# Query products in single k-steps between the experts, experts in groups of two, and the last tile finished in halves

### Which function is being tuned?

```python
def block(xb):
    q = (xb @ w_q).reshape(PEER_TOK_BLOCK, PEER_HEADS, 2, PEER_HALF)
    sc = jnp.einsum('thad,hakd->thak', q, sub_keys).astype(jnp.float32)
    s_top, i_top = lax.top_k(sc, PEER_TOPK)
...
    s_fin, pos = lax.top_k(cand_s, PEER_TOPK)
    idx = jnp.take_along_axis(cand_i, pos, axis=-1).reshape(PEER_TOK_BLOCK, E)
    g = jax.nn.softmax(s_fin, axis=-1).reshape(PEER_TOK_BLOCK, E)
    act = jax.nn.gelu(jnp.einsum('td,ted->te', xb, u_tab[idx]).astype(jnp.float32), approximate=False)
    return jnp.einsum('te,ted->td', (g * act).astype(xb.dtype), v_tab[idx])
```

### What was edited?

Five things change. The query product of a head is issued one k-step at a time, a step behind every second expert, from expert 3 of the tile before to expert 1 of the second tile (in unit 2, a step behind every expert); its two halves get two PSUM banks, and the copies of keys and queries and the key scores move with it. From unit 5 on, the experts are handled in groups of two in place of four; units 0 to 4 keep four, and the last unit has two fours and then 2, 2, 2, 1, 1. The top-k pieces stay at the ends of fours, and those of unit 5 and 6 are dealt out anew over units 3 and 4. In the last units the finishing of tiles 0 to 2 moves to earlier experts. The last tile is added, squared, scaled and stored in two halves of 512 columns, with the product by the gain ahead of the wait for the root.

```diff
@@ -56,10 +56,13 @@
 
 PH, PK, TOPK = 8, 128, 16
 PDK = 256
-NSLOTS, GROUP, NDIAG = 11, 4, 8
-GROUPS = ((0, 4), (4, 8), (8, 12), (12, 16))
-LAST_GROUPS = ((0, 4), (4, 8), (8, 12), (12, 14), (14, 15), (15, 16))
+NSLOTS, NDIAG = 11, 8
 UNITS = (T // P) * PH
+FOURS = ((0, 4), (4, 8), (8, 12), (12, 16))
+TWOS = tuple((e, e + 2) for e in range(0, 16, 2))
+LAST_GROUPS = ((0, 4), (4, 8), (8, 10), (10, 12), (12, 14), (14, 15), (15, 16))
+GROUPS_OF = [FOURS] * (NT + 1) + [TWOS] * (UNITS - NT - 2) + [LAST_GROUPS]
+GROUPS_BEFORE = [sum(len(g) for g in GROUPS_OF[:n]) for n in range(UNITS)]
 
 LAG_W = (NT - 1) * P
 M1W = 2 * NT * P - P
@@ -85,8 +88,9 @@
 
 TOPKS = [(((1, 0), (1, 1)), ((1, 2), (1, 3)), (), ()), (((2, 0), (2, 1)), ((2, 2), (2, 3)), (), ()),
          (((3, 0), (3, 1)), ((3, 2), (3, 3)), (), ()),
-         (((4, 0), (4, 1)), ((4, 2), (4, 3)), ((5, 0), (5, 1)), ((5, 2), (5, 3)))]
-TOPKS += [tuple(((n + 2, g),) for g in range(4)) for n in range(4, UNITS - 2)] + [((),) * 6] * 2
+         (((4, 0), (4, 1)), ((4, 2), (4, 3)), ((5, 0),), ((5, 1),)),
+         (((5, 2), (5, 3)), ((6, 0), (6, 1)), ((6, 2),), ((6, 3),))]
+TOPKS += [tuple(((n + 2, g),) for g in range(4)) for n in range(5, UNITS - 2)] + [((),) * 4] * 2
 
 
 def shape_constants():
@@ -411,10 +415,14 @@
             sp.wait_ge(s("q_proj"), 2 * h + 2 * NT)
             load(wq_t, packed(w_q, h + 1), "ld_wq")
             load(keys_t, keys[bass.ds(h + 1, 1)].rearrange("o k (a d) -> k (o a) d", a=2), "ld_wq")
-        for t in range(NT):
+        for t in range(NT - 1):
             sp.wait_ge(s("y_ready"), t + 1)
             load(out_v[:, t, :], acc[:, t, :], "stored")
-        sp.wait_ge(s("stored"), NT * 16)
+        for half in range(2):
+            cols = slice(half * 512, (half + 1) * 512)
+            sp.wait_ge(s("y_ready"), NT + half)
+            load(out_v[:, NT - 1, cols], acc[:, NT - 1, cols], "stored")
+        sp.wait_ge(s("stored"), (NT + 1) * 16)
 
 
     @block.tensor
@@ -765,25 +773,27 @@
         tile_scores(1)
 
 
-        def query_product(h, a):
+        def query_step(h, i):
+
+            a, k = divmod(i, KT)
+            if i == 0:
+                keys_of(h, 4)
+            elif i == KT:
+                pe.wait_ge(s("keys_copied"), h + 1)
+            mm = pe.matmul(ps[:, 5 - a, :], wq_t[:, k, a * P:(a + 1) * P], fT[:, k, :], start=(k == 0), stop=(k == KT - 1))
+            if k == KT - 1:
+                mm.then_inc(s("q_proj"), 1)
+
+        def key_scores(h, a):
 
             if a == 0:
-                keys_of(h, 4)
-            else:
-                pe.wait_ge(s("q_copied"), 2 * (h + NT - 1) + 1)
-            product(ps[:, 5, :], lambda k: wq_t[:, k, a * P:(a + 1) * P], lambda k: fT[:, k, :]).then_inc(s("q_proj"), 1)
-
-        def key_scores(h):
-
-            pe.wait_ge(s("topk_done"), NT * h)
-            for a in range(2):
-                pe.wait_ge(s("q_copied"), 2 * (h + NT - 1) + a + 1)
-                if a == 0:
-                    pe.wait_ge(s("keys_copied"), h + 1)
-                for t in range(NT):
-                    last = pe.matmul(ps[:, 6 + a, t * P:(t + 1) * P], pqT[:, a, t * P:(t + 1) * P], keysT[:, a, :],
-                                     start=True, stop=True)
-            last.then_inc(s("scored"), 1)
+                pe.wait_ge(s("topk_done"), NT * h)
+            pe.wait_ge(s("q_copied"), 2 * (h + NT - 1) + a + 1)
+            for t in range(NT):
+                last = pe.matmul(ps[:, 6 + a, t * P:(t + 1) * P], pqT[:, a, t * P:(t + 1) * P], keysT[:, a, :],
+                                 start=True, stop=True)
+            if a == 1:
+                last.then_inc(s("scored"), 1)
 
         def weighted_sum(n):
 
@@ -797,6 +807,8 @@
                     last = pe.matmul(ps[:, 2 * (n % 2) + half, :], diag[e % NDIAG],
                                      rows[:, D + half * 512:D + (half + 1) * 512],
                                      start=(e == 0), stop=(e == TOPK - 1))
+                    if (n, e, half) == (UNITS - 1, TOPK - 1, 0):
+                        last.then_inc(s("half_summed"), 1)
                 last.then_inc(s("slot_used"), 1)
                 if (n, e) == (0, 3):
                     mix(6, 3)
@@ -807,15 +819,15 @@
                     tile_queries(2 + n)
                     tile_scores(2 + n)
                 elif n == 2:
-                    if e in (7, 15):
-                        query_product(1, e // 15)
-                    if e == 15:
-                        key_scores(1)
-                elif 1 <= h < PH - 1:
-                    if t == 0 and e in (5, 11):
-                        query_product(h + 1, e // 6)
-                    elif t == 1 and e == 5:
-                        key_scores(h + 1)
+                    query_step(1, e)
+                    if e == TOPK - 1:
+                        key_scores(1, 0)
+                        key_scores(1, 1)
+                step = TOPK * ((n + 1) % NT) + e - 3
+                if n >= NT - 1 and (n + 1) // NT < PH - 1 and step in range(0, 4 * KT, 2):
+                    query_step((n + 1) // NT + 1, step // 2)
+                if 1 <= h < PH - 1 and t == 1 and e in (5, 11):
+                    key_scores(h + 1, e // 6)
 
         for n in range(UNITS):
             weighted_sum(n)
@@ -1107,15 +1119,13 @@
         copy_f(1)
         copy_q(1)
 
+        def copy_keys(h):
+            act.wait_ge(s("keys_turned"), h + 1)
+            do(keysT, ps[:, 4, 0:256].rearrange("p (a n) -> p a n", a=2)).then_inc(s("keys_copied"), 1)
+
         def copy_queries(h, a):
-            if a == 0:
-                act.wait_ge(s("keys_turned"), h + 1)
-                do(keysT, ps[:, 4, 0:256].rearrange("p (a n) -> p a n", a=2)).then_inc(s("keys_copied"), 1)
             act.wait_ge(s("q_proj"), 2 * (h + NT - 1) + a + 1)
-            do(pqT[:, a, :], ps[:, 5, :]).then_inc(s("q_copied"), 1)
-
-        def groups_of(n):
-            return GROUPS if n < UNITS - 1 else LAST_GROUPS
+            do(pqT[:, a, :], ps[:, 5 - a, :]).then_inc(s("q_copied"), 1)
 
         def square_sum(t):
 
@@ -1130,26 +1140,28 @@
             h, t, b = n // NT, n % NT, n % 2
             if n >= 1:
                 soft_exp(n)
-            for g, (first, end) in enumerate(groups_of(n)):
+            for g, (first, end) in enumerate(GROUPS_OF[n]):
                 four = slice(first, end)
                 act.wait_ge(s("dots_done"), TOPK * n + end)
                 do(gel[:, b, four], dots[:, b, four], ACT.Gelu).then_inc(s("gelu_done"), 1)
-                if (n, g) in ((2, 2), (3, 0)):
+                if (n, end) == (2, 8):
+                    copy_keys(1)
+                elif (n, end) in ((2, 16), (3, 4)):
                     copy_queries(1, n - 2)
-                elif 1 <= h < PH - 1 and t == 0 and g == 2:
-                    copy_queries(h + 1, 0)
-                elif 1 <= h < PH - 1 and t == 1 and g == 0:
-                    copy_queries(h + 1, 1)
-                act.wait_ge(s("w_ready"), TOPK // GROUP * n + g + 1)
+                elif n >= NT - 1 and t == NT - 1 and h + 2 < PH and end == 16:
+                    copy_keys(h + 2)
+                elif 1 <= h < PH - 1 and t < 2 and end == 12:
+                    copy_queries(h + 1, t)
+                act.wait_ge(s("w_ready"), GROUPS_BEFORE[n] + g + 1)
                 for e in range(first, end):
                     if TOPK * n + e >= NDIAG:
                         act.wait_ge(s("slot_used"), TOPK * n + e + 1 - NDIAG)
                     do(diag[e % NDIAG], ident, scale=wgt[:, b, e:e + 1]).then_inc(s("diag_ready"), 1)
-                if (n, g) in ((UNITS - 2, 2), (UNITS - 1, 0), (UNITS - 1, 2)):
-                    square_sum(2 * (n - (UNITS - 2)) - (1 if g == 0 else 0))
-                if (n, g) in ((0, 1), (1, 1)):
+                if (n, end) in ((UNITS - 2, 4), (UNITS - 2, 12), (UNITS - 1, 8)):
+                    square_sum(2 if n == UNITS - 1 else end // 12)
+                if (n, end) in ((0, 8), (1, 8)):
                     mix_square(6 + n)
-                if (n, g) in ((0, 2), (1, 2)):
+                if (n, end) in ((0, 12), (1, 12)):
                     x1_sum(2 + n)
                     copy_f(2 + n)
                     copy_q(2 + n)
@@ -1157,7 +1169,15 @@
         for n in range(UNITS):
             unit(n)
         do(csig[:, 0:1], eps_t, ACT.Sqrt)
-        square_sum(3)
+        for half in range(2):
+            cols = slice(half * 512, (half + 1) * 512)
+            act.wait_ge(s("acc_added"), UNITS + half)
+            do(square_b[:, cols], acc[:, NT - 1, cols], ACT.Square, accum_out=half_ss[:, half:half + 1])
+            act.drain()
+            if half == 0:
+                do(half_ms[:, 0:1], half_ss[:, 0:1], ACT.Identity, scale=1.0 / D, bias=eps_t)
+            else:
+                do(rms[:, NT - 1:NT], half_ss[:, 1:2], ACT.Sqrt, scale=1.0 / D, bias=half_ms[:, 0:1]).then_inc(s("y_rms"), 1)
 
 
     @block.vector
@@ -1544,7 +1564,7 @@
```

(47 more changed lines are left out.)

### What does the profiler show before the change?

The page is one execution under the profiler, slowest core; times in us unless marked ns, Lnnn a source line. Parts: engine busy times, 40 slices in busy tenths (PEclk is TensorE's granted clock), DMA queues, the critical chain, the costliest instruction groups (busy, mean ns, idle before and its releaser), DMA issues.

```text
span 2273.9 us, 23894 instructions
## 1 busy us (share of the span) xinstructions
PE 1988.5 (87%) x8169; PEld 1229.9 (54%) x8169; DVE 1368.7 (60%) x3078; ACT 601.7 (26%) x1435; POOL 826.2 (36%) x586
## 2 busy tenths in 40 slices
PE   5999989999989899989798897898887887887886
PEld 3888878888879897544343343343333333333332
DVE  4422135545547542776867767777767777767766
ACT  4211123333333311332222122222222221212223
POOL 0432223113114231444444444444444344454442
PEclk8999999999989999999899999999999998999999
DMA  7111121221212132699999999999999999999997
GB/s 305 56 56 56 47 93 68 81 111 65 75 56 75 61 113 107 269 393 401 390 399 422 421 421 421 414 407 421 414 420 421 403 422 422 381 412 421 421 422 298
DMA packets 87748, 628.85 MB, mean 277 GB/s; under 512 B 9857, under 2 KB 11745, under 8 KB 13537
## 3 DMA queue, kind: packets, MB, share of 16 engines
q0 software_dynamic: 73728, 536.90, 57.2%
q1 hardware_dynamic: 13920, 90.71, 10.6%
HBM read 625.48 MB, written 2.10 MB: 276 GB/s over the span
## 4 chain that ended last, share of the span: by engine, by line
PE 56%; DMA 27%; DVE 11%; ACT 2%; issue 2%; DVEq 1%; POOL 0%; SPq 0%; ACTq 0%
PE ps L797 15%; DMA region_ab<-in_peer_uv,wring 10%; DMA work<-in_peer_uv,wring 9%; PE ps L424 9%; PE ps L431 8%; PE ps L433 8%; PE ps L432 8%; DMA wring<-in_peer_uv,wring 5%; PE ps L743 2%; PE ps L579 2%; DMA region_u<-in_peer_uv,wring 2%; DVE region_ab L1551 1%; DVE work L1551 1%; DMA region_u<-in_w_mod 1%; PE ps L609 1%
## 5 line engine op out<-in xcount | busy, mean ns | idle before, releaser
L1620 POOL DMA_INDIRECT work<-in_peer_uv,wring x188 | 215.6, 1147 | 316.1 <-PE ps L797 242.1
L1620 POOL DMA_INDIRECT region_ab<-in_peer_uv,wring x186 | 221.1, 1188 | 264.0 <-PE ps L797 246.7
L1551 DVE CUSTOM_DVE_ANT_0 work<-work,region_z 128x1024 f32<-128x1024 f32 x188 | 227.8, 1225 | 116.9 <-DMA work<-in_peer_uv,wring 110.2
L1551 DVE CUSTOM_DVE_ANT_0 region_ab<-region_ab,region_z 128x1024 f32<-128x1024 f32 x186 | 225.3, 1225 | 112.6 <-DMA region_ab<-in_peer_uv,wring 105.8
L827 ACT ACTIVATE wring<-wring 128x4 f32<-128x4 f32 (+2 forms) x162 | 33.6, 207 | 707.6 <-DVE wring L1551 707.2
L797 PE MATMUL ps<-work,wring 128*128 128x512 f32 x380 | 186.8, 640 | 38.3 <-ACT wring L827 38.3
L797 PE MATMUL ps<-region_ab,tables 128*128 128x512 f32 x380 | 184.0, 631 | 34.8 <-ACT tables L827 34.7
L797 PE MATMUL ps<-work,tables 128*128 128x512 f32 x372 | 183.5, 640 | 35.2 <-ACT tables L827 35.2
L797 PE MATMUL ps<-region_ab,wring 128*128 128x512 f32 x364 | 176.5, 633 | 31.0 <-ACT wring L827 31.0
L431 PE MATMUL ps<-w_slots,u_hi 128*128 128x256 f32 (+1 forms) x416 | 144.9, 348 | 16.8 <-DVE w_slots L1229 8.3
L1620 POOL DMA_INDIRECT wring<-in_peer_uv,wring x92 | 109.4, 1189 | 128.2 <-PE ps L797 120.5
(11 more groups left out here) (249 smaller groups left out, 3956.6 us busy)
## 6 DMA issues: line engine op xcount, KB each, us to landing
region_z<-in_w_mod SPq DMA_DIRECT2D x16, 1024.0 KB, 4.9
wring<-in_w_ret SPq DMA_DIRECT2D x8, 1024.0 KB, 7.4
region_ab<-in_w_branch SPq DMA_DIRECT2D x8, 1024.0 KB, 4.9
wring<-in_w_q SPq DMA_DIRECT2D x8, 1024.0 KB, 6.4
region_z<-in_w_gate SPq DMA_DIRECT2D x7, 1024.0 KB, 4.8
wring<-in_w_diff SPq DMA_DIRECT2D x4, 1536.0 KB, 8.0
tables<-in_w_diff SPq DMA_DIRECT2D x4, 1536.0 KB, 7.8
wring<-in_w_mod SPq DMA_DIRECT2D x2, 2048.0 KB, 15.2
```

The costliest lines, as they stand in the source:

```text
L1551: dve.tensor_tensor_reduce(rows, rows, f_sb[:, t, :], 1.0, 0.0, ALU.mult, ALU.add, dots[:, b, e:e + 1]).then_inc(s("dots_done"), 1)
L1620: pool.indirect_dma_start(out=slot[i % NSLOTS], out_offset=None, in_=peer_uv[:, :], in_offset=bass.IndirectOffsetOnAxis(ap=idxs[:, n % NT, ...
```

### What were the times without the change?

| | before |
|---|---|
| time, median of 3 | 2278.21 us (2274.13 to 2279.79) |
| profiled execution: its time, its span | 2276.06 us, 2273.9 us |
| TensorE, VectorE, ScalarE, GpSimd busy | 87%, 60%, 26%, 36% |
| gathers of expert rows (software queue) | 73728 packets, 536.90 MB |
| chain that ended last | PE 56%, DMA 27%, VectorE 11%, ScalarE 2% |
| HBM and SBUF traffic in the last 23 of 40 slices, GB/s | 393 401 390 399 422 421 421 421 414 407 421 414 420 421 403 422 422 381 412 421 421 422 298 |

### What was predicted before the run?

The prediction took the expert stage to be bound by the transfers of the gathered rows. Its terms, 10 + 2 + 5 = 17 us, brought 2278 to about 2261 us, with a range of 2252 to 2271 us.

### Faster or slower?

New time over old: 0.9977, so close to no change.

The kernel with the change takes 2271.09 us (median of 15 runs, 2268.36 to 2278.73), the kernel before in the same comparison 2276.43 us (15 runs, 2271.96 to 2280.19). The ratio is 0.9977, with a 95% interval of 0.9969 to 0.9985: about 5.2 us faster, 0.23%. The profiled execution took 2271.1 us with a span of 2269.3 us.

A forecast was written before the change was run, and what follows sets the result against it.

The forecast's parts named there:

- the term of the dips: Expert stage: query products hold row slots, so four bandwidth dips lack 12.7 us; cutting them up returns some 10 us.
- The term for the first units: First units: cutting up the second head's query product there too gains 2 us more.
- The term for the tail: Last experts and closing work: TensorE starting earlier gains 2.5 us, closing in halves another 2.5 us.
- The way to the other side: All 27 units: extra VectorE-ScalarE rounds and lower TensorE clock cost 0.5 us each, about 2285 us; slower by over 0.3%: 0.05.

The follow-up runs named there:

- the tail alone: Kernel before plus only the last unit's smaller groups, the earlier closing of tiles 0 to 2 and the last tile in halves: 2271.24 us, ratio 0.9985.

### Why was the prediction wrong?

The prediction said 2261 us with 2252 to 2271, and 85% for faster by over 0.3%. Measured were 2271.09 us and 0.23% faster. Its direction held, its size was three times too large. That the time came out beside the upper end of the range is no support for the term of the dips, which gave nothing: that end lies where the 5.4 us found in the tail alone bring the kernel before (2276.43 - 5.4 = 2271.0 us).

**The main cause.** Filling the dips in the gathers' bandwidth gave no time, because the dips were not on the path. A gather of expert rows is spread over 16 parts and is complete when the last is in, and the last part already ran without gaps: from one gather to the next it takes 2.49 us (within 0.1 us), in the kernel before at 353 of the 384 gathers from 96 to 480, after at 357. Most of the other steps lie beside an 8 KB packet of instructions or just behind a load of the next query weights, which were issued at gathers 148, 212, 276 and 340. With the query products almost wholly left out of the kernel before, the 355 GB/s dip rose to 414 GB/s, the stretch from gather 96 to gather 480 took 983.5 us in place of 982.7, and the kernel took 0.9999 of its time (0.9989 to 1.0010). With the change's single query steps and groups of two but the old tail it took 1.0001 (0.9992 to 1.0010). What was gained lies in the tail: 5.4 us less behind the last landing.

**The step that failed** counted the bytes that four dips in GB/s lack as lost time, 12.7 us, and expected some 10 us of it back. It took the sum over all engines' transfers for the path. That the query products hold the slots and so make the dips was right. But in the 40 us that fell to 355 GB/s, the middle one of the 16 parts took 26.9 us from gather 400 to gather 408, where eight steps of 2.49 us are 19.9 us. The sixteenth, 5.5 us behind the middle one at gather 400, worked on what was queued, took 22.0 us and was 0.5 us behind at gather 408. Without the dips the fifteen run ahead instead: the gap between the fifteenth and the sixteenth part, 1.7 us at gather 480 before, grows to 10.4 us, and gathers take 19.2 us from issue to landing in place of 13.5. That the new dips to 403, 393 and 401 GB/s come from slots held by gathers of which fifteen sixteenths are in fits this, but was not tried. From gather 96 to gather 480 the kernel before needs 982.7 us, the one after 984.0 us. What the sixteenth part lost at this deepest of the dips was thus some 2.1 us, and even that did not show in the time when the query products were left out.

**The term for the first units, 2 us,** stood for cutting up the second head's query product there too; it is not shown. In the profiles gather 96 is complete 263.1 us after the first one before and 259.8 us after, so 3.3 us less. But with seven eighths of the later query products left out and the second head's product whole it was 260.2 us, so one profile of each kernel cannot tell whose gain this is. By the end it was spent again: from gather 480 to the last one it is 79.4 us before and 81.9 us after. With the tail alone this stretch took 80.5 us, with the query steps and groups of two but the old tail 81.4 us; what takes the time there is not shown. What of this survives over many runs is at most about 2 us, by the interval of the kernel with the old tail; the runs do not settle it further.

**The term for the tail, 5 us, held in the profiles.** The prediction put 2.5 us on an earlier start of TensorE and 2.5 us on the halves. From the last landing to the end it was 15.7 us and is 10.3 us, so 5.4 us. To the end of TensorE's last work the stretch fell from 7.0 to 4.2 us (2.8 us), and from there to the end of the span from 8.7 to 6.1 us (2.6 us). With the tail alone the kernel took 0.9985 of the time before (0.9976 to 0.9994), with the same 10.3 us behind its last landing; the whole change took 0.9977 (0.9969 to 0.9985). The intervals overlap; whether the rest of the change adds some 2 us is left open.

**The way to the other side** (more rounds between VectorE and ScalarE hold slots so long that units slow down) did not come. From 1200 to 2200 us VectorE now waits 99 times for ScalarE at the weights, 51.7 us in all, about the half microsecond each that was priced. But it had time to spare: its waits for landings fell from 240.2 to 164.7 us and are still there in every unit from the third on. Nor did TensorE's granted clock fall: it was 0.93 before and 0.95 after in these 1000 us. What the change added is code: 212 more instructions on VectorE in all, and two more packets on one instruction queue (49 before, 51 after).

### What carries over to other kernels?

Bandwidth summed over the engines shows that transfers are busy, not which of them sets the end. Before pricing a dip, look at when the last part of each transfer lands: where these steps were equal, better timing had nothing to win. What moved the time here was code loads (18.7 us more for 2496 instructions more) and the work behind the last landing (5.4 us less). Work behind the last landing was on the path in full, and worth cutting even at 0.2% of the time.

### What did the runs show of the hardware?

One of the 16 parts of each gather lags, by up to 12.8 us in the kernel after, while the other fifteen stay within about 2.4 us of each other at the gathers compared (96, 256, 400, 480 and 511). Whether it is the same part each time the records do not tell. That a transfer is complete only when all of its engines have reported is also what the Trainium skill says, in "DMA: Bandwidth & Descriptors", section "Why a DMA increments its semaphore by 16 and not by 1"; the trace agrees, with 16 landing records for each gather and the last 10.4 us behind the fifteenth at gather 480.

The lag grows by steps of about 0.97 us, once in some 21 gathers after the change and some 23 before it, and these steps follow the loading of VectorE's instructions: with 2496 empty instructions more there, one came in some 10 or 11 gathers. The 2496 empty instructions gave 20 packets of 8 KB more, 20 more such steps, and 18.7 us more between gathers 96 and 480. Code of an engine that idles 39% of the span is thus on the path here, at about 7.5 ns for an instruction (18.7 us / 2496). That the same transfer engine carries both is inferred from the matching counts and times; the records do not name engines. Not every packet of 8 KB goes with a step: of 29 between gathers 96 and 480 in the kernel after, nine have none beside them, and whose code they carry is not recorded.

The Trainium skill, "Runtime: NRT & Kernel Launch", section "Instruction fetch mechanics", has an instruction buffer refilled in blocks of 16 KiB over a DMA queue of its own, at a cost that is mostly hidden. In this case the loads of VectorE's code came as 8 KB packets, and their cost was not hidden: the measurement decides, 0.97 us each on a transfer that was the bound.
